# A hybrid decoder layer: VectorE alone makes one block's mixer input, and the decode batch's projections ride on earlier units

### What is the reference?

```python
def layer(x, c, h0, conv0, S0, ...):            # prompt: T = 2048; sample: T = 1
    mod = silu(c) @ w_ada + b_ada                # shift, scale, gate of each of 3 parts
    h = modulate(rms_norm(x, ln_ffn1_pre), sh1, sc1)
    x = x + 0.5 * g1 * rms_norm(swiglu(h, ...), ln_ffn1_post)
    h = modulate(rms_norm(x, ln_mix_pre), shm, scm)     # h * (1 + scale) + shift
    proj = h @ w_in                              # 1024 -> 3072: u, y, q, f, v, g
    ...
    o_lru = rg_lru(causal_conv(u)) * gelu(y)     # 512 channels, a scan over time
    o_hg  = rms_norm(hgrn2(q, f, v)) * silu(g)   # 4 heads of 128, chunks of 64
    mix = concat(o_lru, o_hg) @ w_out
    x = x + gm * rms_norm(mix, ln_mix_post)
    h = modulate(rms_norm(x, ln_ffn2_pre), sh2, sc2)
    x = x + 0.5 * g2 * rms_norm(swiglu(h, ...), ln_ffn2_post)
```

### What does the change do?

Block 2's h (q = 0) is made by VectorE alone: a tensor_tensor of x and 1/rms into `tmp`, and behind it a tensor_scalar with coefficient and shift that writes h. ScalarE's eight shifts of that block go; block 3 and the rest keep the old split. The sample's 24 groups of small matmuls stand with units 2 to 5, in `bPost`; VectorE copies them out in unit 6, and the first statistics matmul of the mixer's output in `bPost` stands later in unit 6 and waits for that copy.

```diff
@@ -1643,8 +1643,8 @@
 
 
 PE_EV = "deven f g u v q y wa wx ktr sc d0 d1 oi o hst stx wo stw"
-ACT_EV = "sh thr ge thn sqx gth Sb thi ub lf yc ys eP A8 vtok eN a hsq a2 rl ln mu re ucb ps preL preR postL postR"
-DVE_EV = "yd xadd st on b b0 mix h hst_ gq mixl res bc tmp gi khT khE qT ktok conv scT zero"
+ACT_EV = "sh thr ge thn sqx gth Sb thi ub lf yc ys eP A8 vtok eN a hsq a2 rl ln mu re ucb preL preR postL postR"
+DVE_EV = "yd xadd st on b b0 mix h hst_ gq mixl res bc tmp gi khT khE qT ktok conv scT zero ps"
 NST = 9
 NCONV = 6
 NU = 16
@@ -1760,7 +1760,7 @@
             tensor_ktr(k, i)
         if 0 <= i - 1 < NU:
             tensor_y(k, i - 1)
-        if has_wout(i):
+        if has_wout(i) and i > 6:
             tensor_stw(k, *wout_block(i))
         if i == 0:
             tensor_deferred(k, 3)
@@ -1776,6 +1776,8 @@
             tensor_stx(k, q, c)
         if 0 <= i < NU:
             tensor_d(k, i, 1)
+        if i == 6:
+            tensor_stw(k, 0, 0)
         if has_wout(i):
             B, dc = wout_block(i)
             tensor_stw(k, B, dc + 1)
@@ -1803,8 +1805,6 @@
     pe, m, j = k.nc.tensor, k.m, 8 * q + c
     if c == 0 and q:
         pe.wait_ge(m["preL"], q)
-    if j == 16:
-        pe.wait_ge(m["ps"], 1)
     pe.wait_ge(m["sqx"], j + 1)
     pe.matmul(k.bPre[:], k.ones_d[:], k.sq[j % 2][:], start=(c == 0), stop=(c == 7)).then_inc(m["stx"], 1)
 
@@ -1813,7 +1813,7 @@
 
     pe, m, j = k.nc.tensor, k.m, 8 * B + dc
     if dc == 0:
-        pe.wait_ge(*((m["postL"], B) if B else (k.act_ln, F1_NORM)))
+        pe.wait_ge(*((m["postL"], B) if B else (m["ps"], 1)))
     pe.wait_ge(m["ys"], j + 1)
     pe.matmul(k.bPost[:], k.ones_d[:], k.sq[2 + j % 2][:], start=(dc == 0), stop=(dc == 7)).then_inc(m["stw"], 1)
 
@@ -1824,14 +1824,14 @@
 def tensor_sample_piece(k, what, n, w):
 
     pe, m = k.nc.tensor, k.m
-    if not 8 <= n < 12:
+    if not 2 <= n < 6:
         return
-    if what == "f" and n == 8:
-        pe.wait_ge(m["preL"], 2)
+    if what == "f" and n == 2:
+        pe.wait_ge(k.act_ln, F1_NORM)
         pe.wait_ge(k.dve_s1, 6)
     o = (FIRST[what] + n % 4) * NS
     for c in range(8):
-        pe.matmul(k.bPre[:, o:o + NS], w[:, c, :], k.hsT[:, c, :], start=(c == 0), stop=(c == 7))
+        pe.matmul(k.bPost[:, o:o + NS], w[:, c, :], k.hsT[:, c, :], start=(c == 0), stop=(c == 7))
 
 
 def tensor_piece(k, what, n, bank):
@@ -2008,8 +2008,6 @@
             scalar_thr(k, i - 1)
         if i == 1:
             scalar_down(k, 1, 15)
-        if i == 13:
-            scalar_ps(k)
         if 0 <= i - 2 < NU:
             scalar_ge(k, i - 2)
         if 0 <= i - 1 < NU:
@@ -2032,7 +2030,7 @@
         if 0 <= i < NU:
             scalar_ub(k, i)
         q, chunks = scale_chunks(i)
-        for c in chunks:
+        for c in chunks if q else ():
             scalar_shift_h(k, q, c)
         if 0 <= i - 1 < NU:
             scalar_hsq(k, i - 1)
@@ -2073,15 +2071,6 @@
     scalar_shift_h(k, 3, 7)
 
 
-def scalar_ps(k):
-
-    act, m = k.nc.scalar, k.m
-    act.wait_ge(m["y"], 12)
-    act.wait_ge(k.dve_s1, 6)
-    act.activation(out=k.ps[:], in_=k.bPre[:, 0:24 * NS].rearrange("p (f t) -> p f t", t=NS),
-                   func=AF.Copy).then_inc(m["ps"], 1)
-
-
 def scalar_sqx(k, q, c):
     act, m, j = k.nc.scalar, k.m, 8 * q + c
     b = PRE[q][0]
@@ -2327,6 +2316,8 @@
             vector_mixl(k, i - 2)
         if 1 <= i < NU:
             vector_ktok(k, i)
+        if i == 6:
+            vector_ps(k)
         for B, c in res_chunks(i + 1):
             vector_res(k, B, c, k.tmpR)
         if 0 <= i - 1 < NU:
@@ -2379,6 +2370,14 @@
         vector_residual(k, blk, c, k.yv[blk - 2][:, c, :], k.G[0])
 
 
+def vector_ps(k):
+
+    dve, m = k.nc.vector, k.m
+    dve.wait_ge(m["y"], 6)
+    dve.wait_ge(k.dve_s1, 6)
+    dve.tensor_copy(k.ps[:], k.bPost[:, 0:24 * NS].rearrange("p (f t) -> p f t", t=NS)).then_inc(m["ps"], 1)
+
+
 def vector_y(k, B, dc, bank):
 
     dve, m, j = k.nc.vector, k.m, 8 * B + dc
@@ -2401,7 +2400,16 @@
     b, l = PRE[q]
     if c == 0:
         dve.wait_ge(m["preR"], q + 1)
-    dve.wait_ge(*((m["sh"], j - 1) if j >= 2 else (k.dve_x, 32)))
+    if q == 0:
+        if c == 0:
+            dve.wait_ge(m["y"], 4)
+            dve.wait_ge(k.dve_x, 32)
+        dve.tensor_tensor(k.tmp[j % 2][:], k.x[:, b, c, :], k.rpre[:], ALU.mult).then_inc(m["tmp"], 1)
+        dve.wait_ge(m["tmp"], j + 1)
+        dve.tensor_scalar(k.hT[0][:, c, :], k.tmp[j % 2][:], k.A[l][:, c, 0:1], k.shT[:, 8 * l + c, 0:1], ALU.mult,
+                          ALU.add).then_inc(m["sh"], 1)
+        return
+    dve.wait_ge(m["sh"], j - 1)
     dve.scalar_tensor_tensor(k.tmp[j % 2][:], k.x[:, b, c, :], k.A[l][:, c, 0:1], k.rpre[:], ALU.mult,
                              ALU.mult).then_inc(m["tmp"], 1)
```

### What did one profiled run look like?

One profiled execution on the slowest core, in us unless ns is written; L12 is line 12 of the kernel. 1 busy time (PEld: TensorE's weight loads), 2 busy tenths in 40 slices (PEclk: granted clock), 3 DMA queues, 4 the chain that ended last, 5 costly groups with the idle time before them and its releaser, 6 DMA issues.

```text
span 1409.7 us, 26176 instructions; the slowest of 8 cores (1405.4 to 1409.7 us)
## 1 busy us (share of the span) xinstructions
PE 1304.0 (93%) x8821; PEld 664.9 (47%) x8821; DVE 681.9 (48%) x1253; ACT 634.6 (45%) x1069; POOL 262.9 (19%) x501
## 2 busy tenths in 40 slices
PE   1699999999999998888898987899999999999997
PEld 1354444444444444444454433344444444444787
DVE  2322222345422375888788888576632345421033
ACT  3311113461121556778988888742233462111122
POOL 2122121112331232111122121111112211121000
PEclk8699999999999999989999998999999999999999
DMA  9977985449997998655676674757966755796112
GB/s 199 143 111 111 178 162 91 66 79 139 141 141 110 130 146 132 83 77 85 101 115 92 98 111 62 101 79 133 200 116 83 122 74 99 164 147 100 25 43 81
DMA packets 93089, 157.51 MB, mean 112 GB/s; under 512 B 10400, under 2 KB 32800, under 8 KB 91808
## 3 DMA queue, kind: packets, MB, share of 16 engines
q0 software_dynamic: 71568, 129.86, 63.8%
q1 hardware_dynamic: 21392, 25.99, 5.7%
HBM read 272.59 MB, written 13.05 MB: 203 GB/s over the span
## 4 chain that ended last, share of the span: by engine, by line
PE 73%; DVE 8%; issue 7%; ACT 7%; DMA 3%; DVEq 1%; ACTq 0%; POOL 0%; POOLq 0%
PE pb L904 21%; PE pb L915 21%; PE pb L977 11%; PE pb L797 5%; PE pb L1843 4%; PE pb L1912 3%; DMA ring<-w_ada 2%; DVE tmp L637 2%; DVE regC L2490 1%; PE pb L1900 1%; DMA ring<-w_up 1%; ACT sqm L538 1%; DVE regC L2566 1%; PE pb L461 1%; ACT regA L615 1%
## 5 line engine op out<-in xcount | busy, mean ns | idle before, releaser
L904 PE MATMUL pb<-regA,ring 128*128 128x512 bf16 x1408 | 335.2, 381 | 5.0 <-DMA ring<-w_up 3.4
L915 PE MATMUL pb<-regA,ring 128*128 128x512 bf16 x1408 | 334.5, 381 | 0.3 <-ACT rs L1188 0.3
L1268 DVE TENSOR_TENSOR regC<-sg,pb 128x512 bf16<-128x512 f32 x176 | 120.9, 687 | 391.3 <-PE pb L915 366.4
L1100 ACT ACTIVATE sg<-pb 128x512 f32<-128x512 f32 x176 | 105.0, 597 | 407.3 <-PE pb L904 404.0
L977 PE MATMUL pb<-regC,ring 128*128 128x512 bf16 x1056 | 231.6, 379 | 0.2 <-ACT sqm L538 0.2
L915 PEld LDWEIGHTS pb<-regA,ring 128*128 128x128 bf16 x1408 | 138.3, 98 | 168.8 <-issue 4.4
L904 PEld LDWEIGHTS pb<-regA,ring 128*128 128x128 bf16 x1408 | 131.5, 98 | 154.3 <-issue 9.0
L1843 PE MATMUL pb<-regA,ring 128*128 128x512 bf16 x640 | 158.3, 393 | 2.8 <-ACT sqm L2148 1.4
L977 PEld LDWEIGHTS pb<-regC,ring 128*128 128x128 bf16 x1056 | 102.0, 98 | 121.9 <-issue 1.2
L431 POOL DMA_DIRECT2D ring<-w_down x105 | 55.4, 529 | 214.7 <-PE pb L977 118.9
L1843 PEld LDWEIGHTS pb<-regA,ring 128*128 128x128 bf16 x640 | 60.7, 100 | 73.2 <-issue 16.9
(11 more groups left out here) (276 smaller groups left out, 1549.0 us busy)
## 6 DMA issues: line engine op xcount, KB each, us to landing
ring<-w_in POOLq DMA_DIRECT2D x96, 256.0 KB, 5.0
ring<-w_gate POOLq DMA_DIRECT2D x88, 256.0 KB, 6.0
ring<-w_up POOLq DMA_DIRECT2D x88, 256.0 KB, 6.3
ring<-w_ada POOLq DMA_DIRECT2D x72, 256.0 KB, 6.3
ring<-w_down POOLq DMA_DIRECT2D x70, 256.0 KB, 5.3
ring<-w_out POOLq DMA_DIRECT2D x40, 256.0 KB, 4.6
xT_sb<-xT SPq DMA_DIRECT2D x4, 2048.0 KB, 14.4
ring<-w_down POOLq DMA_DIRECT2D x35, 192.0 KB, 4.7
```

The lines of the kernel that those rows point to most:

```text
L904: mm = pe.matmul(pg[:], wg[:, c, :], k.hT[bi][:, c, :], start=(c == 0), stop=(c == 7))
L915: mm = pe.matmul(pu[:], wu[:, c, :], k.hT[bi][:, c, :], start=(c == 0), stop=(c == 7))
L1100: act.activation(out=k.sg[n % 2][:], in_=k.pb[n % 2][:], func=AF.Silu).then_inc(k.act_silu, 1)
L1268: dve.tensor_tensor(k.actT[bi][:, j, :], k.sg[n % 2][:], k.pb[2 + n % 2][:], ALU.mult).then_inc(k.dve_act, 1)
```

### How long did it take before?

| | |
|---|---|
| time before, median of 3 | 1409.67 us (1408.76 to 1602.38) |
| profiled execution, time | 1410.75 us |
| its span, slowest core | 1409.7 us (cores 1405.4 to 1409.7) |
| PE busy | 1304.0 us (93%) |
| DVE busy | 681.9 us (48%) |
| ACT busy | 634.6 us (45%) |
| PE share of the chain that ended last | 73% (DVE 8%, ACT 7%, issue 7%) |

### What was expected?

No engine alone was taken to bound the mixer's units. Units 5 to 7 (+2.2 us), units 2 to 5 (+1.2) and the give-back from unit 8 on (-3.8) summed to -0.4 us: 1409.3 us, range 1403.5 to 1414.0.

### Did it help?

The kernel needs nearly the same time, 0.27% more.

The changed kernel takes 1412.69 us (median of 9 runs) against 1408.6 us for the kernel before, measured beside it: a ratio of 1.0027 with a 95% interval of 1.0018 to 1.0037, so about 3.8 us slower. The predicted time was 1409.3 us. Some executions of every kernel fall into a slower state of the chip; ratios are taken over the others, so a difference given here as ratio times the time before can differ a little from that of two medians.

What follows compares the result with a forecast made beforehand.

Steps and rivals of the forecast that it cites:

- the three terms of the sum: Mixer: +2.2 us in units 5 to 7, +1.2 us in units 2 to 5, -3.8 us given back from unit 8 on.
- What bounds units 5 to 7: Units 5 to 7: no engine alone; VectorE and ScalarE almost without idle time, ScalarE's exponential waiting for VectorE's scan.
- The price of a chunk: VectorE, units 5 to 7: a chunk of h goes from about 0.7 us to 0.69 + 0.17 + 0.54 = 1.4 us.
- How much of it is passed on: Units 5 to 7: +1.2 us in unit 5, +0.9 in 6 with the copy, +0.1 in 7 where VectorE waits for TensorE.
- The copy: Unit 6: VectorE's copy of the projections takes about 0.45 us, counted within that unit's +0.9 us.
- What units 8 to 13 give back: Moved projections, 0.21 us per group: nearly all back in units 8, 9, half in 10, 11 (-3.3 us); wait and copy -0.5.
- What units 2 to 5 lose: Units 2 to 5: TensorE waits anyway, so only about a quarter of the added projections' 4.9 us shows, +1.2 us.
- The rival named: VectorE binds units 5 to 7, projections delay units 2 to 5 fully: 5.6 + 4.9 - 3.8 = +6.7 us, 1416.4 us; no separate chance.

Runs made afterwards that it cites:

- the one with the scan first: The changed kernel with VectorE's work on h in units 5 to 7 put behind the unit's cumulative scan: 1413.55 us, ratio 1.0027 to the kernel before.

### Why was the prediction wrong?

The prediction was 1409.3 us, no change worth speaking of, as the balance of a loss of 2.2 us in units 5 to 7, a loss of 1.2 us in units 2 to 5, and 3.8 us given back in units 8 to 13. The kernel became 3.8 us slower. The main cause is VectorE's second operation for block 2's h: with that half of the change alone the kernel took 1411.13 us against 1409.02 us (ratio 1.0016, 2.3 us), and with one more operation per chunk on VectorE and nothing else changed it was 4.2 us slower. With the second operation left out of the changed kernel, and the shift with it, the time was 3.7 us below the kernel before. VectorE runs a cumulative scan once in each unit, and the mixer is measured from scan to scan. Cores of equal granted clock took 145.3 to 145.4 us from unit 4's scan to unit 11's before, 147.2 us with h on VectorE alone, and 148.1 to 148.4 us with the whole change. Of the last 1 us the place of VectorE's copy of the projections is the cause: with only the copy put later they took 147.2 to 147.5 us. That part rests on the traces; the timed runs with the copy put later (ratio 1.0032, 1.0018 to 1.0046) do not show it.

By the profiles the three terms of the sum came out at +3.5, +0.3 and -0.8 us, together 3.0 us, where +2.2, +1.2 and -3.8 us were predicted. The rest of the measured 3.8 us is not located.

**What bounds units 5 to 7.** The prediction saw that both engines are nearly always busy, and that ScalarE's exponential waits for VectorE's scan, so that relieving ScalarE brings nothing there. That holds: ScalarE now waits 1.38, 1.16 and 1.85 us for the scan. Adding the operation to the kernel before, with ScalarE's shifts kept, gave the same mean over the cores (148.6 us) as moving the work over, and at most 0.9 us more on cores of equal clock. "Almost without idle time" was too strong for VectorE, though: from unit 5's scan to unit 8's it was the least busy of the three engines in the kernel before, 49.58 of 59.95 us, with TensorE at 52.34 and ScalarE at 55.02 us (core 1; columns: PE, PEld, DVE, ACT, POOL busy, granted clock, DMA share, GB/s):

```profile
641.68:701.63 59.95, 52.34 (x369) 26.50 (x367) 49.58 (x94) 55.02 (x90) 11.61 (x22) 1.00 0.67 98
```

**The price of a chunk.** The sum took 1.4 us for the new pair; it takes 1.25 us, as 0.10 us and not 0.17 us lie between the two operations and the next one starts 0.09 us before the second has ended. That was slightly too dear. The added work is 8 x 0.58 = 4.7 us less the two waits of 0.97 us, or 2.8 us.

**How much of it is passed on.** This step failed. The prediction took +1.2 us in unit 5, which came out at 1.0 us. For units 6 and 7 it took +1.0 us, the copy included, and let the rest vanish where VectorE waits for TensorE; up to unit 8's scan they cost 2.5 us more. Some was indeed absorbed: the stretch behind unit 7's scan fell by 0.87 us. But in its own stretch the added work was passed on in full, and on top came two pauses inside VectorE's rows of operations that the kernel before does not have, 0.46 us idle each, which cost about 0.35 us each on every core. Their cause stays open.

With h moved to VectorE alone, lateness bred one cost more on six of eight cores: TensorE waited 2.21 us on core 1, and its granted clock stood at 0.74 over 6.5 us, in which sixteen matmuls took 4.60 us, against 3.61 us at 1.00 on core 2. In the whole change this befell one core of eight; on core 1 TensorE waited 1.68 us there, at a granted clock of 1.00. The Trainium skill says in "TensorE: Matmul & The Clock Gate", Part 1, that a clock gate lowers TensorE from 2.4 to 1.2 GHz by how busy it has been; by that rule, the trace agrees.

**The copy.** The sum priced it at 0.45 us of VectorE and missed its wait: the copy stands ahead of the scan of unit 5's recurrence, while the last projections come with TensorE's y matmuls, so VectorE idled for 1.58 us. With the copy put later in unit 6 the stretch between the scans of units 6 and 7 fell from 22.47 to 21.39 us: 1.1 us of the wait was paid, and the copy itself cost nothing. On cores of equal clock this is the 1 us by which the whole change exceeds its first half.

**What units 8 to 13 give back.** This is the step that failed most. The prediction took nearly all of TensorE's 0.21 us per group as gain in units 8 and 9, half of it in 10 and 11, and 0.5 us for a wait and ScalarE's copy: 3.8 us. The stretch from unit 8's scan to unit 11's became 0.8 us shorter in the changed kernel, and 0.9 us with the projections moved alone; from unit 11's scan to unit 13's nothing came back (41.0 us before and after). The window views of core 1, VectorE's units 8 and 9, before and then after (columns: PE, PEld, DVE, ACT, POOL busy, granted clock, DMA share, GB/s):

```profile
701.63:739.47 37.84, 36.90 (x332) 20.50 (x331) 31.62 (x62) 33.56 (x55) 8.44 (x16) 1.00 0.76 112
```

```profile
701.04:738.07 37.03, 35.66 (x243) 18.12 (x242) 31.60 (x61) 33.58 (x55) 8.45 (x16) 1.00 0.79 112
```

Twelve groups at 0.21 us are 2.5 us (and all 24 are 5.0 us, not 4.9); the two units became 0.81 us shorter. TensorE's busy time fell by 1.24 us only, its idle time rose from 0.94 to 1.37 us, and ScalarE is busy for 33.58 and VectorE for 31.60 of 37.03 us. TensorE led the chain there; that ScalarE and VectorE stood close behind it is inferred from these shares, and no run tests it. The unit from scan 10 to scan 11, where VectorE adds the residuals, did not change (23.2 us in both).

**What units 2 to 5 lose.** Predicted 1.2 us; in the changed kernel's profiled execution it was 0.3 us from scan 1 to scan 4, and about 0.8 us over all executions with the projections there. This term was too large, and its error of 0.4 to 0.9 us offset a part of the others. With the projections moved alone the kernel took 1409.77 us, ratio 1.0007 (0.9996 to 1.0017): a move meant to shift TensorE's work into idle time neither costs nor brings what can be measured.

**The rival named.** The prediction's slower case had VectorE binding all of units 5 to 7 and passing everything on. For VectorE its mechanism was the right one. Its 1416.4 us was too high: it left out the 1.94 us of waits that vanish and the 0.87 us absorbed behind unit 7's scan, and charged the projections in full in units 2 to 5 (4.9 us, where the mean over the executions was about 0.8 us). It kept the 3.8 us given back, which was wrong as well.

### What carries over to other kernels?

Busy shares do not tell which engine an added operation will hurt. Here VectorE was the least busy of three engines in the stage (83%, with TensorE at 87% and ScalarE at 92%), and what was added to it was paid in full in its own stretch. Work taken off ScalarE brought only the waits that it had caused VectorE: the relief of eight shifts was worth 1.7 us while those waits existed, and at most 0.9 us once VectorE's own second operation had covered them. Before counting a shorter engine as gain, look how far behind it the next one stands in the same window. And place a copy in an engine's fixed order where its input is long ready: one that stands a few operations too early costs more by its wait than by its work.

### What had not been expected of the hardware

A fused operation with two tensor inputs and a per-partition scalar took 0.67 us from start to start, and splitting it in two took 1.25 us from start to start, the second operation having one tensor input and taking 0.55 us. The tensor_tensor alone took 0.68 to 0.69 us. The Trainium skill, in "VectorE: DVE Perf Modes", section "The TRN2 errata", states (N + 151) / 0.96 ns for a tensor_tensor add in fp32, which is 691 ns for 512 elements; the trace agrees.

Cores of one execution differ in fixed places: the stretch from scan 1 to scan 4 took 62.3 to 66.6 us, and that from scan 12 to scan 13 either about 20.1 to 20.5 or about 21.2 to 22.0 us, on different cores and whatever was edited. Much of this goes with the granted clock. From 12 to 13 all cores that took 20.1 to 20.5 us had 1.00, and those of the changed kernel, at 21.8 to 22.0 us, 0.97 to 0.99; six cores of the kernel with the projections moved alone took 21.2 to 21.3 us at 1.00, so the clock is not all of it. A single profile therefore shows a difference of one microsecond only between cores of equal granted clock, or in stretches where all cores agree, as they do to 0.3 us in each stretch from scan 6 to scan 10, in all kernels but the one with the scan first.
